# A mixture-of-experts scatter made as one-pass products of a one-hot, placed behind the next turn's first gate and up pieces

**Trace summary.** How to read it: one execution, slowest core, us unless ns; L and a number is a source line. 1 busy time by engine, 2 the same in 40 slices (tenths; PEclk the granted TensorE clock), 3 DMA queues, 4 the chain that set the end, 5 groups by cost and what they waited for, 6 DMA issues and landing times. The chain is left out here.

```text
span 3094.4 us, 37580 instructions
## 1 busy us (share of the span) xinstructions
PE 2877.0 (93%) x14894; PEld 2325.8 (75%) x14895; DVE 1879.2 (61%) x1972; ACT 1570.6 (51%) x1791; POOL 19.2 (1%) x45
## 2 busy tenths in 40 slices
PE   7789899788979999999999999979988998999898
PEld 5678799677968778787787877857656996746697
DVE  4474554556668879888798888942613551531454
ACT  3554444474457777777677776732402442321343
POOL 0000000000000000000000000010000000000000
PEclk8889899889989999999999999989999999999999
DMA  7637454564479999898998999944222453313251
GB/s 273 212 143 280 173 180 161 170 212 150 151 282 369 329 351 344 328 369 327 340 355 326 371 328 329 367 151 158 82 105 86 163 187 122 129 55 136 101 206 69
DMA packets 310171, 693.75 MB, mean 224 GB/s; under 512 B 6310, under 2 KB 25236, under 8 KB 310052
## 3 DMA queue, kind: packets, MB, share of 16 engines
q1 hardware_dynamic: 308096, 689.07, 61.5%
q0 software_dynamic: 1344, 2.82, 0.4%
q10 hardware_dynamic: 612, 0.18, 0.0%
HBM read 690.99 MB, written 1.05 MB: 224 GB/s over the span
## 5 line engine op out<-in xcount | busy, mean ns | idle before, releaser
L2160 DVE TENSOR_TENSOR ring_rest<-ring,weights_hi 128x2048 fp32r<-128x2048 f32 x270 | 605.3, 2287 | 34.3 <-ACT weights_hi L1654 33.4
L1654 ACT ACTIVATE weights_hi<-ring 128x2048 fp32r<-128x2048 f32 x270 | 514.2, 1920 | 125.2 <-PE ps L1436 78.8
L1434 PE MATMUL ps<-weights_hi,xg_hi 128*128 128x512 f32 x1008 | 403.1, 400 | 3.6 <-DVE xg_lo L2160 3.6
L1436 PE MATMUL ps<-weights_hi,xg_lo 128*128 128x512 f32 x1008 | 396.1, 393 | 0.0
L1654 ACT ACTIVATE arena<-ps 128x512 f32<-128x512 f32 (+6 forms) x311 | 159.0, 530 | 384.9 <-PE ps L1080 138.2
L1435 PE MATMUL ps<-ring_rest,xg_hi 128*128 128x512 f32 x792 | 310.9, 393 | 0.0
L1654 ACT ACTIVATE arena<-arena 128x256 f32<-128x256 f32 (+6 forms) x240 | 135.4, 595 | 291.8 <-DVEq L2220 65.5
L1453 PE MATMUL ps<-weights_hi,hidden_split_moe 128*128 128x512 f32 x1008 | 282.1, 392 | 0.0
L2160 DVE TENSOR_TENSOR w_split<-ring,w_split 128x1024 fp32r<-128x1024 f32 x128 | 151.1, 1221 | 168.5 <-ACT w_split L1654 168.5
L2160 DVE TENSOR_TENSOR late_rest<-arena,weights_hi 128x2048 fp32r<-128x2048 f32 x108 | 244.8, 2288 | 6.1 <-ACT weights_hi L1654 4.3
L1654 ACT ACTIVATE weights_hi<-arena 128x2048 fp32r<-128x2048 f32 x108 | 207.9, 1925 | 65.0 <-PE ps L1436 34.9
(11 more groups left out here) (244 smaller groups left out, 4784.5 us busy)
## 6 DMA issues: line engine op xcount, KB each, us to landing
ring<-in_moe_w_gate_dram SPq DMA_DIRECT2D x54, 2048.0 KB, 8.0
ring<-in_moe_w_up_dram SPq DMA_DIRECT2D x45, 2048.0 KB, 8.1
ring<-in_moe_w_down_dram SPq DMA_DIRECT2D x36, 2048.0 KB, 7.8
ring<-in_mlp_w_dram SPq DMA_DIRECT2D x32, 2048.0 KB, 8.0
arena<-in_moe_w_down_dram SPq DMA_DIRECT2D x27, 2048.0 KB, 8.0
ring<-in_w_in_dram SPq DMA_DIRECT2D x26, 2048.0 KB, 10.2
ring<-in_w_mod_dram SPq DMA_DIRECT2D x24, 2048.0 KB, 11.4
arena<-in_moe_w_up_dram SPq DMA_DIRECT2D x18, 2048.0 KB, 7.9
```

Source lines behind the costliest of these rows:

```text
L1434: pe.matmul(b, xg_hi[:, k, :], hi[:, i, :], start=(k == 0), stop=False)
L1436: mm = pe.matmul(b, xg_lo[:, k, :], hi[:, i, :], start=False, stop=(k == KD - 1))
L1654: return act.activation(o, i, func, **kw)
L2160: return dve.tensor_tensor(o, a, b, op)
```

**Starting point.**

| | before |
|---|---|
| median of three runs | 3093.51 us |
| the profiled execution | 3096.53 us, span 3094.4 us |
| TensorE matmul busy | 2877.0 us (93%) |
| TensorE weight load busy | 2325.8 us (75%) |
| VectorE busy | 1879.2 us (61%) |
| ScalarE busy | 1570.6 us (51%) |
| VectorE waits ended by ScalarE ahead of the weights' rests in the ring (270 of them, 2287 ns each) | 34.3 us |

**Task.**

```python
def moe_swiglu(h, router_w, router_b, w_gate, w_up, w_down):
    t = h.reshape(B * S, D)                       # 256 x 1024
    logits = (t @ router_w).astype(jnp.float32) + router_b.astype(jnp.float32)
    top_vals, top_idx = lax.top_k(logits, TOP_K)  # TOP_K = 2
    top_w = jax.nn.softmax(top_vals, axis=-1)
    combine = jnp.sum(jax.nn.one_hot(top_idx, N_EXPERTS, dtype=jnp.float32) * top_w[..., None], axis=1)
    out = jnp.zeros((B * S, D), jnp.float32)
    for e in range(N_EXPERTS):
        y = swiglu(t, w_gate[e], w_up[e], w_down[e])   # hidden width 3584
        out = out + combine[:, e:e + 1] * y.astype(jnp.float32)
    return out.astype(h.dtype).reshape(B, S, D)
...
    x = x + g2 * ff                               # ff is the mixture's output here
```

**Patch.** The combine weight no longer stands in the scatter matrix: ScalarE sums each slot's row of `to_tokens` into `slot_weight`, VectorE turns `to_tokens` into a one-hot of zeros and ones (`to_tokens_hot`), and the gating multiplies by `slot_weight` as well. The weighted output is split into a rounded part `y_hi` (ScalarE) and a rest `y_lo` (VectorE), and each of the four scatter products becomes two one-pass products. They leave the seam: those for the first 128 tokens stand behind the two pieces of the next turn's first gate tile, those for the second 128 behind the two of its first up tile, both into the same accumulator banks. ScalarE's silu of the first gate tile moves behind the second scatter, since `y_hi` lies in its memory. The last turn's scatter, behind the loop, is made in the same form.

```diff
 def expert_events():
...
+        if what in ("gate", "up") and (g, half) == (0, 1):
+            events.append(("scatter", 0 if what == "gate" else 1))
...
+        y_hi, y_lo = rounded("y_hi", route_at, D), rounded("y_lo", y_at, D)
+        to_tokens_hot = rounded("to_tokens_hot", to_tokens_at, T)
+        slot_weight = sums[:, 0, 0:1]
...
 # TensorE
-            def scatter(open_tile, last_y):
-
-                last_y()
-                for t in range(TT):
-                    for c in range(2):
-                        b = open_tile(2 * t + c)
-                        done(pe.matmul(b, to_tokens[:, t * P:(t + 1) * P], y_slots[:, c * 512:(c + 1) * 512],
-                                       start=True, stop=True))
+            def scatter(b, t, c):
+
+                cols = slice(c * 512, (c + 1) * 512)
+                pe.matmul(b, to_tokens_hot[:, t * P:(t + 1) * P], y_hi[:, cols], start=True, stop=False)
+                return pe.matmul(b, to_tokens_hot[:, t * P:(t + 1) * P], y_lo[:, cols], start=False, stop=True)
 
             def wait_y(e):
-                pe.wait_ge(sem("to_tokens_ready"), 1 + e)
-                pe.wait_ge(acc_emptied, base_acc + 1 + e)
+                pe.wait_ge(sem("to_tokens_hot_ready"), 1 + e)
+                pe.wait_ge(sem("y_split_ready"), 1 + e)
...
-                scatter(lambda i: open_at(lambda n: ("scatter", n, i), e), lambda: wait_y(e))
                 pe.wait_ge(sem("xg_split_ready"), 1 + e)
...
+                    elif kind == "scatter":
+                        if at[0] == 0:
+                            wait_y(e)
+                        else:
+                            pe.wait_ge(sem("scattered_added"), (2 * e) + 1)
+                        for c in range(2):
+                            mm = scatter(acc(1, c), at[0], c)
+                        done(mm)
                     elif kind == "turn":
                         g = at[0]
+                        if g == 0:
+                            pe.wait_ge(sem("scattered_added"), (2 * e) + 2)
...
 # ScalarE
+            def round_y(e):
+                act.wait_ge(sem("y_gated"), 1 + e)
+                f(y_hi[:, :], y_slots, ACT.Copy).then_inc(sem("y_rounded"), 1)
...
-                for p in range(4, HI_BUFFERS):
+                round_piece(4)
+                round_y(e)
+                for p in range(5, HI_BUFFERS):
                     round_piece(p)
...
+                    elif kind == "scatter":
+                        if at[0]:
+                            act.wait_ge(pe_done, step_at(lambda i: ("scatter", i, 1), e))
+                            f(silu_moe, bank(("moe_gate", 0, 0)), ACT.Silu).then_inc(emptied["act"], 1)
...
 # VectorE
+            def tokens_hot(e):
+                dve.wait_ge(sem("to_tokens_ready"), 1 + e)
+                ts(to_tokens_hot[:, :], to_tokens, 0.0, ALU.is_gt).then_inc(sem("to_tokens_hot_ready"), 1)
...
-                    ins = tt(y_slots[:, c * 512:(c + 1) * 512], acc(0, c), gb[:, 1, c * 512:(c + 1) * 512], ALU.mult)
+                    ins = stt(y_slots[:, c * 512:(c + 1) * 512], acc(0, c), slot_weight,
+                              gb[:, 1, c * 512:(c + 1) * 512], ALU.mult, ALU.mult)
                 ins.then_inc(acc_emptied, 1)
+                dve.wait_ge(acc_emptied, count)
+                dve.sem_inc(sem("y_gated"), 1)
+
+            def rest_of_y(e):
+                dve.wait_ge(sem("y_rounded"), 1 + e)
+                tt(y_lo[:, :], y_slots, y_hi[:, :].bitcast(F32), ALU.subtract).then_inc(sem("y_split_ready"), 1)
...
                 def add_scattered(i):
                     dve.wait_ge(pe_done, step_at(lambda n: ("scatter", n, i), e))
-                    xs = x[:, i // 2, (i % 2) * 512:(i % 2 + 1) * 512]
-                    tt(xs, xs, bank(("scatter", 0, i)), ALU.add).then_inc(emptied["dve"], 1)
+                    for c in range(2):
+                        xs = x[:, i, c * 512:(c + 1) * 512]
+                        ins = tt(xs, xs, acc(1, c), ALU.add)
+                    ins.then_inc(sem("scattered_added"), 1)
...
-                add_scattered(0)
-                add_scattered(1)
                 dve.wait_ge(sem("xg_rounded"), 1 + e)
                 tt(xg_lo[:, :, :], xg, xg_hi[:, :, :].bitcast(F32), ALU.subtract).then_inc(sem("xg_split_ready"), 1)
-                add_scattered(2)
-                add_scattered(3)
-                for p in range(2, HI_BUFFERS - 1):
+                rest_of_piece(2)
+                rest_of_piece(3)
+                rest_of_y(e)
+                for p in range(4, HI_BUFFERS - 1):
                     rest_of_piece(p)
...
+                    elif kind == "scatter":
+                        add_scattered(at[0])
```

More of the change, by code:

```diff
@@ L293, in experts @@
             self.add(("gather", e, 1), "dve")
-            for i in range(2 * TT):
-                self.add(("scatter", e, i), "dve")
             for kind, *at in expert_events():
@@ L301, in experts @@
                     self.add(("moe_T", e, at[0]), "acc")
+                elif kind == "scatter":
+                    self.add(("scatter", e, at[0]), "acc")
                 else:
@@ L579, in program @@
         weighted = expert.cut(TT, P)
+        to_tokens_at = expert.pos
         to_tokens = expert.cut(T)
@@ L1441, in down @@
                     pe.wait_ge(sem("moe_rest_ready"), (p + 1) + e * n_pieces)
+                    if g == 0 and half == 0:
+                        pe.wait_ge(acc_emptied, base_acc + 1 + e)
                     if g < GROUPS - 1:
@@ L1487, in _ @@
             over_turns(pe, expert_turn, skipped)
-            freed_seen["dve"] = plan.nth["scatter", TURNS - 1, 2 * TT - 1]
+            freed_seen["dve"] = plan.nth["moe_up", TURNS - 1, GROUPS - 1]
             freed_seen["act"] = plan.nth["moe_gate", TURNS - 1, GROUPS - 1]
-            scatter(lambda i: open_bank(("last_scatter", i)), lambda: wait_y(TURNS))
+            wait_y(TURNS)
+            for i in range(2 * TT):
+                done(scatter(open_bank(("last_scatter", i)), i // 2, i % 2))
             acc_uses[0] += TURNS + 1
@@ L1996, in expert_turn @@
                         p, what, g, half = at
-                        if (what, half) == ("gate", 1):
+                        if (what, half) == ("gate", 1) and g:
                             act.wait_ge(pe_done, step_at(lambda i: ("moe_gate", i, g), e))
-                            if g:
-                                act.wait_ge(emptied["dve"], nth_at(lambda i: ("moe_up", i, g - 1), e))
+                            act.wait_ge(emptied["dve"], nth_at(lambda i: ("moe_up", i, g - 1), e))
                             f(silu_moe, bank(("moe_gate", 0, g)), ACT.Silu).then_inc(emptied["act"], 1)
@@ L2015, in expert_turn @@
                         act.wait_ge(pe_done, step_at(lambda i: ("back", i), e))
-                        f(to_tokens, acc(1, 0)[:, 0:T], ACT.Copy).then_inc(sem("to_tokens_ready"), 1)
+                        f(to_tokens, acc(1, 0)[:, 0:T], ACT.Copy, accum_out=slot_weight)\
+                            .then_inc(sem("to_tokens_ready"), 1)
             def skipped(e):
@@ L2023, in skipped @@
                 act.sem_inc(sem("to_tokens_ready"), 1)
+                act.wait_ge(sem("y_rounded"), e)
+                act.sem_inc(sem("y_rounded"), 1)
             over_turns(act, expert_turn, skipped)
+            round_y(TURNS)
             taken[0] += TURNS * turn_empties["act"]
@@ L2623, in _ @@
             link(ins)
+            dve.memset(slot_weight, 0.0)
             dve.memset(to_tokens, 0.0).then_inc(sem("to_tokens_ready"), 1)
+            def tokens_hot(e):
+                dve.wait_ge(sem("to_tokens_ready"), 1 + e)
+                ts(to_tokens_hot[:, :], to_tokens, 0.0, ALU.is_gt).then_inc(sem("to_tokens_hot_ready"), 1)
+            tokens_hot(0)
             def find_slots(e):
@@ L2633, in _, with gated_y @@
             scale, shift = modc[:, 1, 3 * KD:4 * KD], modc[:, 1, 2 * KD:3 * KD]
-            def gated_y(before):
+            def gated_y(before, count):
                 dve.wait_ge(pe_done, before)
                 for c in range(2):
-                    ins = tt(y_slots[:, c * 512:(c + 1) * 512], acc(0, c), gb[:, 1, c * 512:(c + 1) * 512], ALU.mult)
+                    ins = stt(y_slots[:, c * 512:(c + 1) * 512], acc(0, c), slot_weight,
+                              gb[:, 1, c * 512:(c + 1) * 512], ALU.mult, ALU.mult)
                 ins.then_inc(acc_emptied, 1)
+                dve.wait_ge(acc_emptied, count)
[3 more added lines that the diff above has]
+                tt(y_lo[:, :], y_slots, y_hi[:, :].bitcast(F32), ALU.subtract).then_inc(sem("y_split_ready"), 1)
             def expert_turn(e):
@@ L2657, in add_scattered @@
                     dve.wait_ge(pe_done, step_at(lambda n: ("scatter", n, i), e))
-                    xs = x[:, i // 2, (i % 2) * 512:(i % 2 + 1) * 512]
-                    tt(xs, xs, bank(("scatter", 0, i)), ALU.add).then_inc(emptied["dve"], 1)
+                    for c in range(2):
```

(19 more changed lines are left out.)

**Estimate beforehand.** The prediction took TensorE to bound the mixture stage. Its terms, 1.8 + 1.6 + 0.3 - 0.2 = 3.5 us a turn, made 31 us over nine turns: slower, 3126 us, between 3108 and 3141.

**Effect.** New time over old: 1.0151, so slower.

The changed kernel takes 3143.02 us (median of four runs, 3142.60 to 3144.14), the kernel before on the same chip 3096.71 us (3090.84 to 3101.29). The ratio is 1.0151, with a 95% interval from 1.0131 to 1.0172: slower by 46 us, just above the forecast range. The profiled execution has a span of 3141.3 us. TensorE's matmul time is 2872.3 us (2877.0 before), so the sum of its busy time hardly changes.

A forecast was written before the change was run, and what follows sets the result against it.

The forecast's parts named there:

- The old scatter is hidden: At the seam between turns: the old scatter's 3.70 us on TensorE lie nearly hidden while VectorE and ScalarE prepare xg_hi and xg_lo.
- The eight products cost 1.8 us a turn on TensorE's path: In each turn's gate and up tiles: eight added one-pass products at 0.23 us each lengthen TensorE's path by 1.8 us.
- The start comes 0.2 us earlier: At the seam: xg_lo comes about 0.4 us earlier without one add, less some 0.15 us for a new wait after the gating.
- The same loss behind each seam would mostly fall into the 1.6 us wait: Behind each seam: clock lost through idle would mostly fall into TensorE's 1.6 us wait before the second scatter.
- the second scatter's wait for the first pair of adds: TensorE reaches the second scatter after about 12.1 us, VectorE finishes the first adds after 13.7 us: 1.6 us a turn.
- the wait of the first transposes for the second pair: On TensorE in each turn: the first transposes wait for VectorE's second pair of adds, some 0.3 us by estimate.
- The last scatter stays near its time: Behind the loop, after the last turn: the last scatter, 5.37 us before, was to keep about its time.

**Why the prediction was right in its side and too small in its size.**

Main cause: the old scatter cost TensorE next to nothing, because all but 0.35 us of its 3.7 us lay in time in which TensorE had to wait for `xg_lo` anyway, and it kept TensorE's clock up. Taken out, it left 4.8 us of idle at each seam, with the first gate product no earlier (8.53 us behind the gather's start, 8.41 before), and the new form then put work and waits where TensorE had been running without gaps. A turn grew by 5.6 us: 2.0 us of lower clock, 1.9 us for the eight products, 1.6 us in which the first transposes wait for the second pair of adds, and 0.1 us at the seam. Nine turns of that are some 50 us; the kernel went from 3096.7 to 3143.0 us, 46 us, and in the two profiled executions, 46.9 us apart, the one after had reached the mixture 3.4 us sooner, in a stage that the change leaves alone.

- **The old scatter is hidden: right.** With the old products cut to 8 of 512 columns and nothing else changed, the kernel before did not get faster but 16 us slower (3108.9 against 3093.1 us), with the first gate product only 0.35 us sooner at each seam and TensorE's clock at half behind it.
- **The eight products cost 1.8 us a turn on TensorE's path: right.** They take 0.91 us for each half. With every wait of the new scatter and the lower clock taken out, the kernel still took 3114.0 against 3095.2 us, and each turn was 1.88 us longer between the first gate product and the first transposes.
- **The start comes 0.2 us earlier: wrong in sign.** The add in front of `xg_lo` did go, but the gating became 0.12 us longer and VectorE waited 0.24 us for its own result, so that it could no longer begin the scaling under the gating's tail. The start came 0.1 us later.
- **"The same loss behind each seam would mostly fall into the 1.6 us wait": this is the step that failed.** The prediction let the second scatter's wait for the first pair of adds, 1.6 us, swallow the lower clock, and priced the wait of the first transposes for the second pair at 0.3 us. The second scatter's wait did vanish behind the slower gate tile. But the transposes hang on a chain beside it, which starts when TensorE ends the turn's fourth piece: ScalarE's rounding of a piece, a table load and the silu, then VectorE's hidden multiply, a rest, and the adds. From the start of that rounding to the transposes it took 8.09 us in the changed kernel, and 8.08 us with the idle at the seam filled by products that nothing reads, where the clock holds. So whatever delays the fourth piece delays the transposes as much, whether the second scatter waits or not. The clock's 2.0 us were paid in full and a wait of 1.64 us at the transposes as well, where the forecast had 1.6 and 0.3. With the idle filled, the gate tile took 5.67 in place of 7.60 us, the two waits came out at 0.85 and 0.53 us, and the kernel took 3130.2 us, near the 3126 us of the forecast: its sum was that of a kernel whose clock holds, and it came that near partly by luck, with one wait priced too high and the other too low.
- **The wait was order, not load.** With the second pair of adds put ahead of the hidden multiply, into 2.8 us that VectorE spent waiting for the silu, the kernel took 3131.0 us, and the transposes waited no more. In that order the forecast's step does hold in part: filling the idle as well brought it to 3124.2 us, a gain of 7 us where the same filling gave 13 in the old order, because part of the slower gate tile now does fall into the second scatter's wait.
- **The last scatter stays near its time: right.** TensorE idled 5.88 us ahead of it in place of 3.35, and its products took 3.75 us in place of 5.37, 0.9 us more in all.

The Trainium skill's page "TensorE: Matmul & The Clock Gate" describes, in its section "HAM oscillation — how this bites in real kernels", a kernel whose TensorE idles before each tile and so begins every tile at half clock. The trace agrees: every one of the eight seams between turns showed a stretch of granted clock 0.50 after, none before. The nine first gate tiles took 66.8 us in all after, and 50.9 us with the idle filled, so by that rule alone the nine turns would lose 16 us. The run with the idle filled was 13 us faster; from the first gate product to the first transposes its nine turns were 15 us shorter in all (198.1 to 183.0 us), so hardly any of the loss had been covered by waits.

What stays open: which limit would come next if the products and VectorE's added work went together. With every wait out and the eight products cut to 8 of 512 columns, VectorE's rest of the hidden tile held TensorE back by 0.87 us a turn, and only 0.8 us of 18.8 came back, less than the runs of one kernel differ by.

**What to carry to other kernels.**

Before moving work off a seam, ask what the engine will do there instead: work under a wait is nearly free, and may also hold TensorE's clock. Price the moved work at its new place by everything that hangs behind it on the other engines, in their order, and don't let two losses share one wait until the other chains that end behind it have been followed too: a wait hides a loss only where nothing else hangs on what the loss delays. Where the idle can't be avoided, filling it with products that nothing reads gave back 13 us here.

**What was not expected of the hardware.**

- The granted clock fell to 0.50 in a seam whose longest idle stretch was 2.11 us, with the four scatter products cut to 8 columns ahead of it, and the gate products behind it began at 0.43 us apiece in place of 0.23 us.
- A wait of VectorE for its own last result cost 0.24 us of idle, and the overlap of the two instructions besides (before, the scaling began 0.08 us ahead of the gating's end).
- Adding 3.6 us of float32 products a turn made the kernel 13 us faster, and leaving most of 3.7 us a turn out made the kernel before 16 us slower.
